# Expert-row sums as 64x64 TensorE quarter matmuls of two slots, folded at a tile's end

**Trace summary.** How to read it: one execution, slowest core, us unless ns; L and a number is a source line. 1 busy time by engine, 2 the same in 40 slices (tenths; PEclk the granted TensorE clock), 3 DMA queues, 4 the chain that set the end, 5 groups by cost and what they waited for, 6 DMA issues and landing times.

```text
span 2917.3 us, 23934 instructions
## 1 busy us (share of the span) xinstructions
PE 2312.1 (79%) x8514; PEld 1268.7 (43%) x8514; DVE 1251.8 (43%) x3225; ACT 692.0 (24%) x2094; POOL 695.0 (24%) x682
## 2 busy tenths in 40 slices
PE   8799976665989997889677787777877778777776
PEld 1477535554737786447523333333333233332221
DVE  1100003210005242220399977776677766764544
ACT  1101012100102221110144333333333333322222
POOL 0000000000000100000243444444444444444342
PEclk9799988777999897999898898889988898899999
DMA  9456451299444312404499999999999999999997
GB/s 344 158 187 228 174 177 49 102 393 359 176 146 153 137 61 87 180 29 162 158 415 420 417 410 398 420 420 418 416 398 420 420 417 399 420 420 420 420 420 316
DMA packets 119767, 850.53 MB, mean 292 GB/s; under 512 B 14796, under 2 KB 15820, under 8 KB 37719
## 3 DMA queue, kind: packets, MB, share of 16 engines
q0 software_dynamic: 85760, 691.32, 58.5%
q1 hardware_dynamic: 32544, 154.88, 14.0%
q10 hardware_dynamic: 1344, 2.81, 0.4%
HBM read 836.62 MB, written 99.37 MB: 321 GB/s over the span
## 4 chain that ended last, share of the span: by engine, by line
DMA 19%; DVE 15%; PE 13%; ACT 2%; issue 1%; POOL 1%; ACTq 0%; POOLq 0%
DMA pr_ring<-in_uv,pr_idx 19%; PE ps L1516 13%; DVE pr_ring L1631 5%; DVE pr_hot L1610 1%; DVE pr_hot L1614 1%; DVE pr_ind L1589 1%; ACT pr_coef L1558 1%; DVE pr_ind L1586 1%; DVE pr_pick L1617 1%; POOL pr_ring L1486 1%; DVE pr_val L1588 1%; DVE pr_rest L1587 1%; DVE pr_val L1585 1%; DVE pr_pos L1589 1%; DVE pr_pos L1586 0%
## 5 line engine op out<-in xcount | busy, mean ns | idle before, releaser
L1516 PE MATMUL ps<-pr_ring,pr_diag 128*128 128x512 f32 (+1 forms) x2304 | 1096.1, 633 | 372.8 <-ACT pr_diag L1562 372.8
L1516 PEld LDWEIGHTS ps<-pr_ring,pr_diag 128*128 128x128 f32 (+1 forms) x2304 | 441.6, 197 | 1024.5 <-issue 521.4
L1631 DVE CUSTOM_DVE_ANT_0 pr_ring<-pr_ring,h 128x1024 f32<-128x1024 f32 x576 | 688.7, 1224 | 397.4 <-DMA pr_ring<-in_uv,pr_idx 396.1
L1486 POOL DMA_INDIRECT pr_ring<-in_uv,pr_idx x576 | 640.2, 1111 | 827.4 <-PE ps L1516 773.7
L355 POOL DMA_DIRECT2D out_win_s<-in_cache x72 | 35.3, 490 | 1147.0 <-PE ps L377 986.1
L1554 ACT ACTIVATE pr_gel<-pr_dots 128x2 f32<-128x2 f32 x288 | 58.6, 203 | 813.6 <-DVE pr_dots L1631 813.6
L486 DVE CUSTOM_DVE_ANT_0 pa_prob<-ps,pa_masks 128x256 f32<-128x256 f32 (+3 forms) x48 | 19.4, 455 | 380.8 <-DMA pa_masks<-in_c_masks 317.2
L1562 ACT ACTIVATE pr_diag<-ident,pr_coef 128x128 f32<-128x128 f32 x512 | 173.6, 386 | 0.0
L1558 ACT ACTIVATE pr_coef<-pr_gel,pr_wgt 128x1 f32<-128x1 f32 x576 | 138.4, 287 | 27.3 <-ACT pr_gel L1554 0.8
L376 PE MATMUL ps<-trunk,ap_ring 128*128 128x288 f32 x384 | 126.2, 411 | 10.7 <-DMA ap_ring<-in_w_attn_qk 10.7
L578 PE MATMUL ps<-trunk,gate_ring 128*128 128x288 f32 x512 | 131.4, 418 | 1.2 <-ACT gate L586 1.2
(11 more groups left out here) (294 smaller groups left out, 2129.5 us busy)
## 6 DMA issues: line engine op xcount, KB each, us to landing
out_win_s<-in_cache POOLq DMA_DIRECT2D x64, 1020.0 KB, 5.5
ada_ring<-in_w_ada SPq DMA_DIRECT2D x12, 2048.0 KB, 11.5
sa_ring<-in_kcacheB SPq DMA_DIRECT2D x8, 2048.0 KB, 12.2
sa_ring<-in_cache SPq DMA_DIRECT2D x8, 2048.0 KB, 13.9
out_win_s<-in_cache POOLq DMA_DIRECT2D x16, 1008.0 KB, 5.6
ap_ring<-in_w_attn_qk SPq DMA_DIRECT2D x6, 2048.0 KB, 10.4
sa_ring<-in_kcacheA SPq DMA_DIRECT2D x8, 1280.0 KB, 14.0
pr_ring<-in_uv,pr_idx POOLq DMA_INDIRECT x576, 14.7
```

The lines of the kernel that those rows point to most:

```text
L1486: pool.indirect_dma_start(ring[:, n % RING, :], None, d["uv"], bass.IndirectOffsetOnAxis(ap=idx[:, i % 2, q:q + 1], axis=0)).then_inc(arri ...
L1516: mm = pe.matmul(ps[0:r, 4 + 2 * (i % 2) + half, :], diag[:, n % RING, 0:r], ring[:, n % RING, o:o + CHUNK], start=q == 0, stop=q == last)
L1631: ins = dve.tensor_tensor_reduce(u, u, e.h2[:, i, :], 1.0, 0.0, ALU.mult, ALU.add, dots[:, n % RING:n % RING + 1])
```

**Old kernel.**

| what | value |
|---|---|
| median of 3 runs | 2918.83 us (2915.43 to 2922.54) |
| profiled execution, its own time | 2919.26 us |
| span in the profile | 2917.3 us |
| mean granted TensorE clock | 0.899 |
| busy: PE, PEld, DVE, ACT, POOL | 2312.1, 1268.7, 1251.8, 692.0, 695.0 us |
| data moved by DMA | 850.53 MB, of it 691.32 MB in the software queue |

**Computes.**

```python
q = (hb @ wq).reshape(blk, P_HEADS, P_QDIM)
s1 = einsum('thd,nd->thn', q[..., :P_HALF], k1)
s2 = einsum('thd,nd->thn', q[..., P_HALF:], k2)
v1, i1 = top_k(s1, 16);  v2, i2 = top_k(s2, 16)
sc, pos = top_k(all 256 sums v1 + v2, 16)       # per head
eidx = the expert (i1 * 128 + i2) at pos
g = softmax(sc)
act = gelu(einsum('td,thkd->thk', hb, u[eidx]))
f = einsum('thk,thkd->td', g * act, v[eidx])
x = x + ga2 * rmsnorm(f, g_post2)
```

**Modification.** Each slot's product with a 128x128 diagonal becomes two products of 64 partitions each. Two slots (a pair) together use the four 64x64 quarters of TensorE, in four PSUM banks: the row half sets the pair of banks, the slot's parity the half of the partitions. The diagonal matrices shrink to 64 columns. At a tile's end ScalarE copies the four banks to SBUF, and four matmuls with shifted identities add them into place (`fold`), in the banks that the scores use otherwise. The sums are no longer double-buffered; the scores of the next tile but one move from the start of a tile to its slot 4. Ring places are given back two at a time. The packed copy of the sample tile's queries is gone: its scores are 64-row matmuls into the two partition halves. Semaphores of the stages up to the sample attention are now cleared and freed there, with a barrier of all engines.

```diff
-        "c_fold": f(np.tile(np.eye(TS), (P // TS, 1))),
+        "c_fold": f(np.pad(np.tile(np.eye(TS), (P // TS, 1)), ((0, 0), (TS, TS)))),
...
+FOLD = 2
 FINISH = 4
+ACC = 4
...
-        diag = sb("pr_diag", [P, RING, P])
+        diag = sb("pr_diag", [P, RING, TS])
+        accs = sb("pr_accs", [P, 4, CHUNK])
...
             def _(pool):
-                for half in range(2):
-                    ins = pool.tensor_copy(packed[:, :, half * TS:(half + 1) * TS],
-                                           e.qT[:, half * PH:(half + 1) * PH, SEQ:T])
-                ins.then_inc(s_pk, 1)
...
-                    for b in range(2 * heads_of(i)):
-                        q = e.qT[:, b, tile_cols(i)] if i < PT else packed[:, b, :]
-                        mm = pe.matmul(ps[:, b // 4, (b % 4) * P:(b % 4 + 1) * P], q,
+                    r = tile_rows(i)
+                    for b in range(2 * PH):
+                        o, at = b // (2 * heads_of(i)) * TS, b % (2 * heads_of(i))
+                        mm = pe.matmul(ps[o:o + r, at // 4, (at % 4) * P:(at % 4 + 1) * P], e.qT[:, b, tile_cols(i)],
                                        keysT[:, b % 2, :], start=True, stop=True)
                     mm.then_inc(s_sc, 1)
 
+                def products(i, q):
+                    n = i * SLOTS + q
+                    pe.wait_ge(s_dg, n + BATCH)
+                    for half in range(2):
+                        o = D + half * CHUNK
+                        for b in range(BATCH):
+                            for g in range(2):
+                                rows = slice(g * TS, (g + 1) * TS)
+                                cols = slice((g + b) % 2 * TS, ((g + b) % 2 + 1) * TS)
+                                mm = pe.matmul(ps[cols, ACC + 2 * g + half, :], diag[rows, (n + b) % RING, :],
+                                               ring[rows, (n + b) % RING, o:o + CHUNK], start=q == 0,
+                                               stop=q == heads_of(i) * TOPK - BATCH)
+                    mm.then_inc(s_v, BATCH)
+
+                def fold(i):
+                    r = tile_rows(i)
+                    pe.wait_ge(s_acc, i + 1)
+                    pe.wait_ge(s_sct, min(i + 2, NCH))
+                    for half in range(2):
+                        for g in range(2):
+                            o = TS - g * TS if i < PT else TS
+                            mm = pe.matmul(ps[0:r, half, :], k.folds[:, o:o + r], accs[:, 2 * g + half, :],
+                                           start=g == 0, stop=g == 1)
+                    mm.then_inc(s_f, 1)
...
                 scores(0)
-                pe.wait_ge(s_pk, 1)
+                scores(1)
                 for i in order:
-                    r = tile_rows(i)
-                    if i + 1 < NCH:
-                        scores(i + 1)
-                    if i >= 2:
-                        pe.wait_ge(s_ft, i - 1)
-                    last = heads_of(i) * TOPK - 1
-                    for q in range(last + 1):
-                        n = i * SLOTS + q
-                        pe.wait_ge(s_dg, n + 1)
-                        for half in range(2):
-                            o = D + half * CHUNK
-                            mm = pe.matmul(ps[0:r, 4 + 2 * (i % 2) + half, :], diag[:, n % RING, 0:r],
-                                           ring[:, n % RING, o:o + CHUNK], start=q == 0, stop=q == last)
-                        mm.then_inc(s_v, 1)
+                    for q in range(0, heads_of(i) * TOPK, BATCH):
+                        if i >= 1 and q == 0:
+                            pe.wait_ge(s_acc, i)
+                        products(i, q)
+                        if i >= 1 and q == FOLD:
+                            fold(i - 1)
+                        if i >= 1 and q == FINISH and i + 1 < NCH:
+                            pe.wait_ge(s_ft, i)
+                            scores(i + 1)
+                fold(NCH - 1)
...
+                def sums_taken(i):
+                    act.wait_ge(s_v, i * SLOTS + heads_of(i) * TOPK)
+                    if i >= 1:
+                        act.wait_ge(s_f, i)
+                    for b in range(4):
+                        ins = act.activation(accs[:, b, :], ps[:, ACC + b, :], ACT.Copy)
+                    ins.then_inc(s_acc, 1)
+
                 def finish(i):
                     r = tile_rows(i)
-                    act.wait_ge(s_v, i * SLOTS + heads_of(i) * TOPK)
+                    act.wait_ge(s_f, i + 1)
...
-                        act.activation(diag[:, o + b, 0:r], k.ident[:] if i < PT else k.fold[:], ACT.Copy,
+                        act.activation(diag[:, o + b, :], k.fold, ACT.Copy,
                                        scale=coef[:, o + b:o + b + 1]).then_inc(s_dg, 1)
...
+                            if i and q == 0:
+                                sums_taken(i - 1)
...
+                sums_taken(NCH - 1)
                 finish(NCH - 1)
...
+        nc.clear_and_free_semaphores(k.early)
+        nc.all_engine_barrier()
+        k.sem = lambda n: ctx.enter_context(nc.semaphore(n))
```

More of the change, by code:

```diff
@@ L197, in _ @@
             def _(act):
-                for dst, src in ((k.ident, "c_ident"), (k.sel, "c_sel"), (k.block, "c_block"), (k.fold, "c_fold"),
+                for dst, src in ((k.ident, "c_ident"), (k.sel, "c_sel"), (k.block, "c_block"), (k.folds, "c_fold"),
                                  (k.iota, "c_iota"), (gcol, "g_pre1")):
@@ L1415, in peer @@
         sc = sb("pr_sc", [P, 2, 2 * PH, NKEYS])
-        packed = sb("pr_packed", [P, PH, P])
         rest = sb("pr_rest", [P, NKEYS])
@@ L1437, in peer @@
         coef = sb("pr_coef", [P, RING])
-        diag = sb("pr_diag", [P, RING, P])
+        diag = sb("pr_diag", [P, RING, TS])
+        accs = sb("pr_accs", [P, 4, CHUNK])
         gate2 = sb("pr_gate2", [P, 2, D])
-        fj = sb("pr_fj", [P, CHUNK])
         fy = sb("pr_fy", [P, D])
@@ L1446, in peer @@
         arrived = [k.sem(f"pr_row{r}") for r in range(RING)]
-        s_pk, s_keys, s_in, s_sc, s_sct, s_nt, s_ex, s_idx, s_dot, s_gel, s_dg, s_v, s_cf, s_fsq, s_fms, s_frt, s_ft, s_y, s_out, s_chain, s_act = (
-            k.sem("pr_" + n) for n in ("packed", "keys", "in", "scores", "scores_taken", "top", "exp", "routed", "dots", "gelu", "diag",
-                                       "values", "coef", "sum_square", "sum_ms", "sum_root", "sum_taken", "y", "out",
+        s_keys, s_in, s_sc, s_sct, s_nt, s_ex, s_idx, s_dot, s_gel, s_dg, s_v, s_cf, s_acc, s_f, s_fsq, s_fms, s_frt, s_ft, s_y, s_out, s_chain, s_act = (
+            k.sem("pr_" + n) for n in ("keys", "in", "scores", "scores_taken", "top", "exp", "routed", "dots", "gelu", "diag",
+                                       "values", "coef", "sums", "folded", "sum_square", "sum_ms", "sum_root", "sum_taken", "y", "out",
                                        "chain", "act"))
@@ L1542, in finish @@
                     for half in range(2):
-                        chain.step(act.activation(fj[0:r, 0:CHUNK], ps[0:r, 4 + 2 * (i % 2) + half, :], ACT.Square,
+                        chain.step(act.activation(fy[0:r, 0:CHUNK], ps[0:r, half, :], ACT.Square,
                                                   accum_out=fss[0:r, half:half + 1]))
@@ L1644, in finish @@
                         o = slice(half * CHUNK, (half + 1) * CHUNK)
-                        ins = dve.scalar_tensor_tensor(fy[0:r, o], ps[0:r, 4 + 2 * (i % 2) + half, :], frs[0:r],
+                        ins = dve.scalar_tensor_tensor(fy[0:r, o], ps[0:r, half, :], frs[0:r],
                                                        gate2[0:r, kind, o], ALU.mult, ALU.mult)
@@ L1668, in build, with early_sem @@
         k = Shared()
-        k.sem = lambda n: ctx.enter_context(nc.semaphore(n))
+        k.early = []
+        def early_sem(n):
+            k.early.append(nc.alloc_semaphore(n))
+            return k.early[-1]
+        k.s_roll = ctx.enter_context(nc.semaphore("rolled"))
+        k.sem = early_sem
         k.ps = ctx.enter_context(nc.psum_tensor("ps", [P, 8, 512], F32))
@@ L1673, in build @@
         k.block = sb("block", [TS, NS])
-        k.fold = sb("fold", [P, TS])
+        k.folds = sb("folds", [P, 3 * TS])
+        k.fold = k.folds[:, TS:2 * TS]
         k.iota = sb("iota", [P, TOPK])
@@ L1677, in build @@
         k.scale1 = sb("scale1", [P, KD, NC])
-        k.s_roll = k.sem("rolled")
         k.rolls = roll_pieces(d)
```

**Outcome.** Change in run time: +1.5%.

The changed kernel takes 2964.74 us (median of 4 runs, 2953.71 to 2968.68) against 2920.68 us for the kernel before (4 runs): a ratio of 1.0147, 95% interval 1.0115 to 1.0178, some 44 us slower. The forecast was 2926 us, between 2913 and 2943. It came out slower, as was held most likely, but by six times the 7 us forecast and outside the range.

What follows compares the result with a forecast made beforehand. The prediction took the expert stage to be bound by its gathers. 2918.8 us plus 2 at the tile boundaries, 4.2 at the end and 1 for barrier and semaphores gave 2926 us, 8 times in 10 between 2913 and 2943.

Steps and rivals of the forecast that it cites:

- The stage is bound by its gathers: Expert stage, from about 1460 us: gathers move 419 GB/s inside a tile, so faster products gain nothing in the steady part.
- The quarters may run one after another: Products of all 288 pairs: 16 instructions in sequence, 7.4 us for a pair, about 3600 us in all; chance 7%.
- At the tile boundaries, scores at slot 4 and a normalisation that waits for the copies and the fold: +2 us in all: Three tile boundaries: quicker products help, but scores block TensorE and VectorE's finish waits for copies and fold; +2 us.
- The scores block TensorE for about 10 us: Tile boundaries: 32 score matmuls of 0.31 us, about 10 us, still block TensorE, now at slot 4.
- At the end, copies and fold less the quicker last products: net +4.2 us: Kernel's end: products fall from 3.66 to about 1.8 us; copies add 2.4 us, fold 3.7 us; net +4.2 us.
- The 10 us of dips at the boundaries could vanish: Tile boundaries: TensorE, with half its work, catches up at once; about 2914 us; chance of faster 0.19.
- 1 us for the barrier and the clearing of semaphores: Barrier and clearing of semaphores: no profile row to price them, so 1 us was left for them.

**Why the prediction was wrong.**

The main cause, shown by experiment: at three tile boundaries VectorE, which does its work in order, waits first for TensorE's fold (its result is normalised at slot 4) and soon after for TensorE's scores (routed from slot 8 on). While it waits it makes no dot products, so no ring places come free and the gathers run dry. The changed kernel needed 38.4 us more than the kernel before from its first to its last dot product. Moving the scores to the end of the tile before took 27.7 of these away (2940.11 us in all); moving the normalisation to slot 12 as well took 11.6 more (2924.52 us, ratio to the kernel before 1.0009, 0.9996 to 1.0022). Nothing else of the change was undone in those runs. Over the three boundaries of the five kernels, what the gathers lost rises with what VectorE waited, nearly microsecond for microsecond. Lost is what the transfers fall short of 420 GB/s in the windows from 1760 to 1860, 2080 to 2180 and 2400 to 2520 us of each trace:

| kernel | waits for squares and scores, us | lost, us |
|---|---|---|
| scores and normalisation moved | 8.1 | 1.6 |
| before | 17.6 | 12.0 |
| scores moved | 27.4 | 18.1 |
| before, with scores at slot 5 | 37.3 | 31.1 |
| after | 55.7 | 48.5 |

Point by point:

- The stage is bound by its gathers, so that a faster product gains nothing in the steady part. Right. The rate inside a tile is 419 GB/s before and after, though TensorE is busy 139 us instead of 202 in the same 270 us. On the limit itself, the Trainium skill (DMA: Bandwidth & Descriptors, "Where 436 GB/s comes from") gives 435 GB/s as the ceiling of the fabric and says that for transfers between HBM and SBUF the HBM side binds, at about 358 for a core, half of what it gives for a stack that two cores share. These gathers come from HBM and run at 419 GB/s over 270 us, on the one core that this kernel uses, so here the lower figure is not the limit and the trace lies near the upper one.
- The quarters may run one after another (chance 7%, about 3600 us). They don't. At clock 1.00 the 16 instructions of a pair of slots take 1.95 us, where the 8 instructions of whole products took 3.66. The Trainium skill (TensorEngine Tiling (Array Packing), "Key Properties") says that tiles can execute their weight loads and matmuls in parallel, and the trace agrees.
- At the tile boundaries, scores at slot 4 and a normalisation that waits for the copies and the fold: +2 us in all. This is the step that failed. It named both causes, but looked only at how long the scores block TensorE, and set the sum at 2 us without working out how long VectorE would stand. Before, VectorE stood 2.8 us for the squares of the sums and 2.4 to 3.4 us for the scores at a boundary, and the first boundary already lost 3.5 us of transfer, so there was no slack left to pay with. In the changed kernel it stood 9.0 to 10.8 us at slot 4 and 7.1 to 9.8 us at slot 8, 12 to 14 us more at each of three boundaries: 38.1 us in all, against the 38.4 us by which the stretch of the dot products grew. At the fourth boundary, to the sample tile, it stood 8.4 us at slot 4, but had no scores to wait for and no routing to do behind that. Nearly nothing was lost there (410 GB/s in its worst 20 us). So one such wait by itself can be covered; that the routing of a head, some 10 us without a dot product, is what leaves no slack at the other three was not tested by itself.
- The scores block TensorE for about 10 us. This was read too dear: it multiplies a mean duration of 0.31 us by 32, but these instructions overlap. The same row's busy time, 18.4 us for 128 of them, gives 4.6 us, and in the changed kernel they took 4.95. So what was missed was not TensorE's time but where the scores stand in its order.
- The order was readable in the code. In the kernel before, TensorE did the scores ahead of a tile's first products, and what VectorE waited for at slot 8 was only ScalarE's copy of them (2.03 us). In the changed one they stand behind the fold, the normalisation and the products of slots 4 and 5. With that alone moved in the kernel before, behind the whole products of slot 5, it took 2937.53 us against 2920.94, and the stretch from first to last dot product grew by 7.1 us for each boundary.
- At the end, copies and fold less the quicker last products: net +4.2 us. The mechanism was right and the size too small: the time from last dot product to end grew by 8.3 us in the trace of the changed kernel, and by 6.1 in the one with scores and normalisation moved. The fold was put at 3.7 us, from 0.46 us for an instruction; it took 6.42 us at a granted clock of 0.57, and 5.36 at 0.69. At the first boundary, at a clock of 1.00, it did take 3.70. With the last tile back to whole products, without copies and fold at its end, this time was 15.5 us, against 15.2 in the kernel before.
- The 10 us of dips at the boundaries could vanish, for about 2914 us. They do vanish, once scores and normalisation are moved: 416 to 420 GB/s at all three boundaries. But that kernel isn't faster for it. From first to last dot product it shrank by 0.9 us only, because its trace is slower elsewhere: 414 to 417 GB/s inside the tiles instead of 419 to 420, some 5.6 us, and 376 instead of 404 in the first tile from 1480 to 1500 us, 1.3 us. Why is open.
- 1 us for the barrier and the clearing of semaphores. About right: from the sample attention's last product to the first one of the merge gates, with the barrier between them, it is 172.2 and 172.6 us in the two traces without it and 172.7 to 173.3 in the four with it. The first gather starts at 1431.7 and 1435.2 us in the two and at 1438.0 to 1442.4 us in the four. Most of that arises ahead of the barrier, in the prompt attention, whose softmax steps take 113.4 and 118.2 us from first to last in the two and 119.4 to 122.9 us in the four. No experiment was made on it, and with two executions against four, spread by 3 to 5 us among themselves, it isn't shown to come from the change.

That the clock fell (0.899 to 0.812 over the span) looked like a rival cause. With scores and normalisation moved it was 0.822 and the kernel ran in the time of the kernel before, so there the clock cost only what is in the tail. In the changed kernel it also lengthened the waits: the products ahead of the scores at the first boundary took 3.69 us at clock 0.50, 1.7 more than at 1.00.

**What to carry to other kernels.**

When work is taken off an engine that isn't the limit, nothing is won there; look at what the rearrangement makes the in-order engines wait for. Price a moved operation by how long the engine that keeps the limiting queue filled will stand still for it, and compare this with the slack at that place: if the rate already dips there, there is little. Look at the stops that follow one another closely together, waits and other work alike: here a single wait of 8.4 us was covered by the transfers already issued, and at the boundaries with more stops nearly every microsecond of waiting was lost. Issue work that is needed at a fixed slot (scores, a fold's result) far ahead of its consumer, and place its consumer as late as the buffers allow.

**What the runs showed of the hardware.**

- Four quarter products of 64 rows and 64 columns run side by side in f32: 1.95 us for the 16 instructions of a pair of slots at a clock of 1.00, against 3.66 for the 8 instructions of whole ones. The recorded duration of one instruction is then nearly the same (602 ns against 598), so neither this duration nor the count shows the gain; the busy time does. The mean over the whole kernel (805 ns) is longer because of the stretches at a lower clock.
- With half the products to do, TensorE is granted less: 0.74 in the stretch inside a tile where it was 0.89, with 139 us busy of 270 instead of 202. The same 16 instructions took 3.15 us in a stretch at 0.60 and 3.69 us in one at 0.50, so part of the gain is given back in the few places where someone waits for TensorE.
